# Sample attention: one block-diagonal score product per unit, and the mask added on VectorE from re-read rows

## The diff under test

The bf16 product that put the mask into PSUM (a 0/1 matrix that picks stream `b`'s 16 mask rows for all 128 rows) is gone. The mask is written to memory once, during the prompt stage, and for each stream its 16 rows are read back eight-fold into a 128x2176 bf16 tile (544 KB), of which there are two. VectorE adds that tile while it takes the maximum. The two 64x64 score products of a chunk become one 128x128 product: the weights `q_u` hold the two heads' queries on the diagonal and zeros elsewhere. GpSimd clears `q_u` at the start and makes four copies for each stream in place of two.

```diff
+    def load_mask(self, sp, io, dst, b):
+        rows = io["mask_t"][DEC_T * b:DEC_T * (b + 1)]
+        sp.dma_start(dst[:, :], rows.unsqueeze(0).broadcast_to([2 * GROUP, DEC_T, A_KEYS])).then_inc(self.mask_in[b % 2], 16)
...
+            sp.wait_ge(mask_set, 1)
+            sp.dma_start(io["mask_t"], mask_s[:, :]).then_inc(mask_out, 16)
             sp.wait_ge(maxed, searched + 2)
             first.load(sp, io)
+            sp.wait_ge(mask_out, 16)
+            first.load_mask(sp, io, first.mask, 0)
...
+            def load(b):
+                if b == 1:
+                    first.load_mask(sp, io, masks[1], 1)
+                if b:
+                    for p in range(2):
+                        sp.wait_ge(qk_done, (b * 2 + (p - 1)) * NCHK)
+                        sp.dma_start(keys[:, p], io["cache_k"][b, p]).then_inc(keys_in[p], 16)
+                if b >= 2:
+                    sp.wait_ge(pv_done, b * 2 - 2)
+                    first.load_mask(sp, io, masks[b % 2], b)
+                sp.dma_start(vals[:, b % 2], io["cache_v"][b]).then_inc(vals_in[b % 2], 16)
+
+            for b in range(DEC_B):
+                load(b)
...
+            pool.memset(q_u[:, :, :, :, :], 0.0).then_inc(q_cleared, 1)
...
-                    pool.tensor_copy(q_u[:, p], q[:, GROUP * p:GROUP * (p + 1), :].rearrange("p g (b t) -> p g b t", t=DEC_T)[:, :, b, :])\
-                        .then_inc(q_set, 1)
+                    for half in range(2):
+                        rows = slice(half * HEAD_D, (half + 1) * HEAD_D)
+                        src = q[rows, GROUP * p:GROUP * (p + 1), :].rearrange("p g (b t) -> p g b t", t=DEC_T)[:, :, b, :]
+                        pool.tensor_copy(q_u[rows, p, half], src).then_inc(q_set, 1)
...
-                pe.matmul(out[:, 0:e - a], rows_of[:, b, :], mask_s[:, a:e], start=True, stop=False)
-                for half in range(2):
-                    rows = slice(half * HEAD_D, (half + 1) * HEAD_D)
-                    rhs = keys[rows, p, a:e] if c < NCHK - 1 else k_sb[rows, p, T_PROMPT:T]
-                    i = pe.matmul(out[rows, 0:e - a], q_u[rows, p].rearrange("p g t -> p (g t)"), rhs, start=False, stop=True)
-                i.then_inc(qk_done, 1)
+                rhs = keys[:, p, a:e] if c < NCHK - 1 else k_sb[:, p, T_PROMPT:T]
+                pe.matmul(out[:, 0:e - a], q_u[:, p].rearrange("p h g t -> p (h g t)"), rhs, start=True, stop=True).then_inc(qk_done, 1)
...
+                if c == 0 and p == 0:
+                    dve.wait_ge(mask_in[b % 2], 16 * (b // 2 + 1))
                 dve.wait_ge(qk_done, u * NCHK + c + 1)
                 if c == 0 and u >= 2:
                     dve.wait_ge(turned, (u - 1) * NCHK)
-                dve.tensor_scalar(probs[:, p, a:e], qk[c][:, 0:e - a], 0.0, None, ALU.add, ALU.max,
-                                  accum_out=part_max[:, p, c:c + 1]).then_inc(read, 1)
+                dve.tensor_tensor_reduce(out=probs[:, p, a:e], in0=qk[c][:, 0:e - a], in1=masks[b % 2][:, a:e], scale=1.0, scalar=-3e38,
+                                         op0=ALU.add, op1=ALU.max, accum_out=part_max[:, p, c:c + 1]).then_inc(read, 1)
```

More of the change, by code:

```diff
@@ L1248, in dsa_constants @@
     b_row = rows // DEC_T
-    spread_b = ((b_row[:, None, None] == np.arange(DEC_B)[None, :, None]) & (t_row[:, None, None] == t_row[None, None, :]))
     other = np.where(b_row[:, None] == np.arange(DEC_B)[None, :], 0.0, NEG)
-    bf = mybir.dt.np(BF16)
     r = np.arange(2 * GROUP)
@@ L1255, in dsa_constants @@
     return {"sel_half": sel_half, "own_head": own_head, "cos": np.concatenate([cos, cos]), "sin": np.concatenate([sin, sin]), "same_t": same_t,
-            "spread_b": spread_b.astype(bf), "other": other.astype(np.float32)}
+            "other": other.astype(np.float32)}
 def dsa_space(nc, env):
@@ L2068, in __init__ @@
         self.q = take("as_q", [P, QB, T_SAMPLE])
-        self.rows_of = take("as_rows_of", [P, DEC_B, P], BF16)
-        self.end = t_at["as_rows_of"] + 2 * DEC_B * P
+        self.mask = take("as_mask0", [P, A_KEYS], BF16)
+        self.end = t_at["as_mask0"] + 2 * A_KEYS
+        self.mask_in = [env["sem"](f"as_mask_in{n}") for n in range(2)]
         self.keys_in = [env["sem"](f"as_keys_in{n}") for n in range(2)]
         self.consts_in = env["sem"]("as_consts_in")
+    def load_mask(self, sp, io, dst, b):
+        rows = io["mask_t"][DEC_T * b:DEC_T * (b + 1)]
+        sp.dma_start(dst[:, :], rows.unsqueeze(0).broadcast_to([2 * GROUP, DEC_T, A_KEYS])).then_inc(self.mask_in[b % 2], 16)
     def load(self, sp, io):
@@ L2077, in load @@
         sp.dma_start(self.q[:, :, :], io["q_t"][:, :, T_PROMPT:T].rearrange("j p t -> p j t")).then_inc(self.consts_in, 16)
-        sp.dma_start(self.rows_of[:, :, :], io["spread_b"]).then_inc(self.consts_in, 16)
 def attend_prompt_phase(nc, env, x):
@@ L2144, in attend_prompt_phase @@
         first = env["sample_first"] = SampleFirst(nc, env)
+        mask_set, mask_out = sem("ap_mask_set"), sem("ap_mask_out")
         searched = 2 * blocks.index((SEARCHED[-1][0], 0))
@@ L2295, in finish_samples @@
                     dve.tensor_tensor(dst, spread(tail[:, :].unsqueeze(1), dst.shape), spread(other[:, :].unsqueeze(2), dst.shape),
-                                      ALU.add)
+                                      ALU.add).then_inc(mask_set, 1)
             FINISH_PARTS = 3 + Search.PARTS
@@ L2377, in attend_sample_phase @@
     io, const, sem, tick = env["io"], env["const"], env["sem"], env["tick"]
-    k_sb, v_sb, mask_s, o_t = env["k"], env["v"], env["mask_s"], env["o_t"]
+    k_sb, v_sb, o_t = env["k"], env["v"], env["o_t"]
     first = env["sample_first"]
-    keys, q, rows_of, keys_in, consts_in = first.keys, first.q, first.rows_of, first.keys_in, first.consts_in
+    keys, q, keys_in, mask_in, consts_in = first.keys, first.q, first.keys_in, first.mask_in, first.consts_in
     take = Space(nc, first.end, env["end"]).take
+    masks = first.mask, take("as_mask1", [P, A_KEYS], BF16)
     vals = take("as_vals", [P, 2, PAST // P, N_KV * HEAD_D])
     probs, probs_t = take("as_probs", [P, 2, A_KEYS]), take("as_probs_t", [P, A_KEYS])
-    q_u = take("as_q_u", [P, 2, GROUP, DEC_T])
+    q_u = take("as_q_u", [P, 2, 2, GROUP, DEC_T])
     chunks = pieces(A_KEYS)
@@ L2399, in attend_sample_phase @@
             sem("as_" + n) for n in ("q_set", "qk_done", "read", "exped", "turned", "turned_out", "pv_done", "o_out", "o_turned", "o_copied"))
-        maxed, x_back = sem("as_maxed"), sem("as_x_back")
+        maxed, x_back, q_cleared = sem("as_maxed"), sem("as_x_back"), sem("as_q_cleared")
         block = ctx.enter_context(nc.Block())
@@ L2426, in _ @@
         def _(pool):
-            pool.wait_ge(consts_in, 32)
+            pool.memset(q_u[:, :, :, :, :], 0.0).then_inc(q_cleared, 1)
+            pool.wait_ge(q_cleared, 1)
+            pool.wait_ge(consts_in, 16)
             def put_q(b):
@@ L2440, in _ @@
         def _(pe):
-            pe.wait_ge(consts_in, 32)
             def scores(u, c):
@@ L2446, in scores @@
                 if c == 0:
-                    pe.wait_ge(q_set, u + 1)
+                    pe.wait_ge(q_set, 2 * (u + 1))
                     pe.wait_ge(keys_in[p], 16 * (b + 1))
@@ L2533, in maxima @@
             def maxima(u, c):
-                p = u % 2
+                b, p = divmod(u, 2)
                 a, e = chunks[c]
+                if c == 0 and p == 0:
+                    dve.wait_ge(mask_in[b % 2], 16 * (b // 2 + 1))
                 dve.wait_ge(qk_done, u * NCHK + c + 1)
@@ L2791, in program @@
     io["q_t"] = nc.dram_tensor("q_t", (QB, P, T), F32, kind="Internal").ap()
+    io["mask_t"] = nc.dram_tensor("mask_t", (P, A_KEYS), BF16, kind="Internal").ap()
     io["x_keep"] = nc.dram_tensor("x_keep", (P, KB, T), F32, kind="Internal").ap()
```

## The program it belongs to

```python
logits = jnp.einsum('btkgd,btskd->btkgs', qg, kg, preferred_element_type=F32) * scale
logits = jnp.where(valid[:, :, None, None, :], logits, -jnp.inf)
p = jax.nn.softmax(logits, axis=-1).astype(vg.dtype)
o = jnp.einsum('btkgs,btskd->btkgd', p, vg)
```

## Where the time went without the edit

| what | before |
| --- | --- |
| time, median of 3 | 3590.3 us |
| profiled execution: its time, and its span | 3591.05 us, 3589.5 us |
| TensorE busy in the span | 3353.9 us (93%) |
| in the stretch 2470 to 2510 us: TensorE, VectorE, ScalarE busy | 39.41, 13.71, 16.03 us of 40 |
| granted TensorE clock in that stretch | 1.00 |
| mean of one VectorE copy with maximum, 128x512, from PSUM (L2539) | 692 ns, 64 times |
| mean of one VectorE product of two tensors, 128x512, one from PSUM (L2346) | 692 ns, 2 times |

### Profiler output for the unedited kernel

One profiled execution on the slowest core, in us unless ns is written; L12 is line 12 of the kernel. 1 busy time (PEld: TensorE's weight loads), 2 busy tenths in 40 slices (PEclk: granted clock), 3 DMA queues, 4 the chain that ended last, 5 costly groups with the idle time before them and its releaser, 6 DMA issues. The chain is left out here.

```text
span 3589.5 us, 50252 instructions
## 1 busy us (share of the span) xinstructions
PE 3353.9 (93%) x19636; PEld 3004.6 (84%) x19652; DVE 2121.7 (59%) x3935; ACT 1169.3 (33%) x1961; POOL 238.4 (7%) x349
## 2 busy tenths in 40 slices
PE   5999999989999999999789958999999999999997
PEld 4999999879999999998536934545598999999996
DVE  5676777755555555557787666643335555554556
ACT  4433333341111111123357766764423111111112
POOL 3000000010000000020000011000020000000002
PEclk8999999989999999999579968999999999999998
DMA  2111111111111111112012210114411111111111
GB/s 95 43 49 43 43 48 43 43 33 42 41 37 47 47 42 36 42 38 93 13 59 78 76 44 18 39 38 186 183 58 39 36 48 43 47 36 42 44 39 67
DMA packets 57358, 191.69 MB, mean 53 GB/s; under 512 B 7016, under 2 KB 23408, under 8 KB 52528
## 3 DMA queue, kind: packets, MB, share of 16 engines
q1 hardware_dynamic: 52992, 167.89, 14.2%
q0 software_dynamic: 4144, 20.71, 1.5%
HBM read 166.64 MB, written 21.93 MB: 53 GB/s over the span
## 5 line engine op out<-in xcount | busy, mean ns | idle before, releaser
L292 PE MATMUL ff1lin<-ff1h_hi,ff1w_hi 128*128 128x384 f32 x1056 | 354.7, 336 | 7.4 <-DVE ff1w_lo L286 6.0
L292 PE MATMUL ff0lin<-ff0h_hi,ff0w_hi 128*128 128x384 f32 x1056 | 353.8, 335 | 4.4 <-DVE ff0w_lo L286 4.4
L294 PE MATMUL ff1lin<-ff1h_hi,ff1w_lo 128*128 128x384 f32 x1056 | 353.9, 335 | 0.0
L293 PE MATMUL ff1lin<-ff1h_lo,ff1w_hi 128*128 128x384 f32 x1056 | 353.9, 335 | 0.0
L293 PE MATMUL ff0lin<-ff0h_lo,ff0w_hi 128*128 128x384 f32 x1056 | 353.3, 335 | 0.0
L294 PE MATMUL ff0lin<-ff0h_hi,ff0w_lo 128*128 128x384 f32 x1056 | 353.2, 335 | 0.0
L292 PE MATMUL hg_lin<-hg_h_hi,hg_w_hi 128*128 128x384 f32 x768 | 267.1, 348 | 15.2 <-POOL hg_h_lo L165 13.7
L293 PE MATMUL hg_lin<-hg_h_lo,hg_w_hi 128*128 128x384 f32 x768 | 259.8, 338 | 0.0
L294 PE MATMUL hg_lin<-hg_h_hi,hg_w_lo 128*128 128x384 f32 x768 | 259.5, 338 | 0.0
L292 PEld LDWEIGHTS ff1lin<-ff1h_hi,ff1w_hi 128*128 128x128 f32 x1056 | 199.1, 189 | 9.2 <-DVE ff1w_lo L286 6.6
L292 PEld LDWEIGHTS ff0lin<-ff0h_hi,ff0w_hi 128*128 128x128 f32 x1056 | 198.7, 188 | 4.8 <-DVE ff0w_lo L286 4.7
(11 more groups left out here) (429 smaller groups left out, 7503.6 us busy)
## 6 DMA issues: line engine op xcount, KB each, us to landing
ff_raw<-in_weights SPq DMA_DIRECT2D x132, 512.0 KB, 3.6
hg_raw<-in_weights SPq DMA_DIRECT2D x40, 512.0 KB, 3.6
as_keys<-in_cache_k SPq DMA_DIRECT2D x16, 1024.0 KB, 4.9
as_vals<-in_cache_v SPq DMA_DIRECT2D x8, 2048.0 KB, 9.9
se_keys<-in_cache_ki SPq DMA_DIRECT2D x8, 1024.0 KB, 4.9
pb_raw<-in_weights SPq DMA_DIRECT2D x12, 512.0 KB, 3.6
x<-in_x SPq DMA_DIRECT2D x3, 1536.0 KB, 7.2
x_keep<-x POOLq DMA_DIRECT2D x1, 4608.0 KB, 18.4
```

The source lines that it names most:

```text
L292: pe.matmul(out, w_hi, x_hi, start=start, stop=False)
L293: pe.matmul(out, w_hi, x_lo, start=False, stop=False)
L294: return pe.matmul(out, w_lo, x_hi, start=False, stop=stop)
```

## Timing with the edit

New time over old: 1.0067, so slower.

The kernel after the change takes 3613.15 us (median of 4, 3609.46 to 3614.61), against 3590.17 us before: a ratio of 1.0067, 95% interval 1.0054 to 1.0079. It is 23 us slower, where 18 us faster was forecast.

A forecast was written before the change was run, and what follows sets the result against it. The prediction took TensorE to bound the sample stage: 31 us saved there, less 12 us of new mask stalls and 1 us on GpSimd, a gain of 18 us, gave 3572 us, range 3559 to 3585.

The forecast's parts named there:

- The bound and the mechanism: Sample stage: TensorE, busy 39.41 of 40 us, sets the pace; a late mask delays VectorE's masked pass, scaling, TensorE's turned output.
- the landing of the mask: Mask loads from stream 2 on: 544 KB land near 6.5 us after issue, stalling six streams about 2 us each, 12 us.
- The named way to the other side: Eight-fold mask read uses few or shared DMA engines, lands after 11 us or later: 36 us stalls, 3596 us; slower 0.05.
- The saving: TensorE's score chunks: mask product and merged products save 0.42 us a chunk, some 1.9 us a unit, 31 us for 16.
- The VectorE and GpSimd terms: VectorE's masked pass costs 0.69 us like the one replaced, within idle time; GpSimd's clearing and four copies cost 1 us once.

## Review

### Why the prediction was wrong

**The bound and the mechanism were right.** The prediction held that TensorE sets the pace of the sample stage, that what leaves its program leaves the time, and that a late mask would stop VectorE's first masked pass, behind it the scaling, and behind that TensorE's turned output, for six streams. All of that is in the trace after: six waits of VectorE for the mask, and TensorE idle before the turned output, 39.4 us in these six.

**The step that failed is the landing of the mask.** The prediction scaled it by bytes: keys land 4.9 us after issue and 2048 KB more by 9.9 us, so 544 KB more should land near 6.5 us, a stall of 2 us in each of six streams, 12 us in all. It was used 11.4 us after its issue, TensorE idled 6.6 us a stream, and the six cost 52 us. The form of the load is the cause: its outermost dimension is 8, the eight-fold repeat. With the same bytes at the same place in the queue as 128 rows in one list, written to memory eight times beforehand, the load landed 6.0 us after its issue (median), TensorE's longest wait was 1.5 us, and the kernel took 3561.15 us, 52 us less: for that form the prediction's landing of 6.5 us would have held. The repeat itself is innocent: 8 blocks of different rows (masks that are not the streams' own) took 3610.84 us against 3613.15 us with repeated rows, 16 blocks 3578.36 against 3579.76 us. Fewer blocks were slower still, 3635.99 us with 4 and 3667.12 us with 2; with 2 blocks the wait ended in a stretch in which 0.13 of the 16 DMA engines were busy at 52 to 57 GB/s, about two engines, and with 4 blocks 0.27 to 0.33, about four to five.

The Trainium skill states the rule, in "DMA: Bandwidth & Descriptors", section "Rules for kernel authors": the slowest dimension of a DMA's patterns sets how many engines carry it, so that a leading repeat of c copies keeps the whole DMA on at most c engines. The runs agree for 2 blocks, and for 4 nearly, where the values stand in the same queue, by the shares above. For 8 blocks no row shows the number of engines, since the DMA share stands at 0.9 and above through most of the wait while as little as 150 to 191 GB/s move.

**The named way to the other side was the right one.** The prediction said that the mask might use few DMA engines and land after 11 us or later, and gave 3596 us for it. The landing came as said there, 11.4 us; that few engines carry the load is not shown for 8 blocks. A slower kernel had a chance of 0.05, which was too little, and the price was 17 us too low: the stalls cost 52 us and not 36, and the second stream added 8, of which a larger saving (39 us and not 31) gave 8 back.

**The stall costs more than its length.** While TensorE idles, its granted clock falls from 1.00 to 0.50, that is from 2.4 to 1.2 GHz, and the first product after the wait takes 1.92 us in place of 1.02. A stream takes 27.6 us, and 18.88 us where no mask is late; of the difference of 8.7 us, 6.6 are idle time and about 2.2 the slow clock (4.44 us after the wait for instructions that take 2.27 us one unit later). Six streams make 52 us. With a wait of 1.78 us, where the mask was one list of 128 rows, the clock stayed at 1.00.

**The second stream was left out of the sum.** Its mask is loaded early, behind the first values, and its first keys queue behind that: TensorE waited 5.4 us for them, again with a slow clock behind it. From the last transposes before this wait to the first ones after it TensorE took 13.3 us (2417.18 to 2430.47), and 4.8 us in the kernel with a single mask load (2418.11 to 2422.87): 8.5 us. With the 52 us this makes up the 61 us between the profiled spans of the two kernels (3613.1 and 3552.3 us). It is the form of the mask load here too: as one list of 128 rows at the same place it left no such wait.

**The saving was under-priced, and split wrongly.** The prediction had 0.42 us a chunk, 0.31 for the mask product and 0.12 for the merge. The chunk fell by 0.51 us, from 1.81 to 1.30: 0.21 by the mask (the kernel with the mask on VectorE and two half products: 3576.13 us) and 0.30 by the merge (the merge alone: 3568.67 us). The merge let the instructions around the product follow sooner as well: the mask product held TensorE for 0.21 us in place of 0.31, the product for 0.86 in place of 1.01, the transposes for 0.44 in place of 0.49. A stream fell from 23.7 to 18.88 us, 39 us for eight, where 31 were forecast. The Trainium skill says in "TensorEngine Tiling (Array Packing)", section "Key Properties", that a change of tiling mode drains TensorE. The trace fits, since from the transposes to half products it is 0.59 us (mask on VectorE) and from the transposes to a whole product 0.44, but no run here separates a drain from other costs.

**The VectorE and GpSimd terms held.** The prediction priced VectorE's masked pass like the one that it replaces, and GpSimd's clearing and copies at 1 us. The masked pass takes 690 ns (mean of 64) against 692, and with one mask load for the whole stage, stream 0's mask for all, the kernel took 3554.0 us, 39 to 40 us less than before (ratio 0.9891). That is what TensorE's program saves, so nothing else in the change costs time that can be seen.

The sum as measured: -39 us from TensorE's program, +52 from six late masks, +8 from the second stream (stream 1), 21 us, against 23 us between the medians. **The main cause of the slower time is that the mask load, in 8 blocks and asked for after a stream's second keys, lands 11.4 us after its issue and stops TensorE for 6.6 us in each of six streams;** with the same loads issued one unit earlier the kernel takes 3553.07 us, 1.2% less than before the change (ratio 0.9884, 0.9868 to 0.9901).

What stays open: why 8 blocks take as long as they do (6.5 us beyond the keys, where 128 rows in a list take 1.1), why 150 to 191 GB/s move at nearly full DMA share, where 431 to 442 move with 128 rows, and why 16 blocks still land about 1.4 us later than one list of 128 rows (7.4 and 7.7 us against 6.0 and 6.3). The profile has no rows by DMA engine.

### What to carry to other kernels

Price a DMA by its access pattern and not by its bytes: look at the outermost dimension first, and keep a small repeat out of it; here 128 rows in a list cost a fifth of the wait of 8 blocks of 16 (8.2 and 39.9 us). When a change moves work from an engine that is full to a load, ask for the load as early as its buffer is free, because here a late tile stopped the full engine for 6.6 us and then slowed it for 2.2. Products of half the array between products of the whole array can cost more than one whole product padded with zeros: here 0.30 us for each chunk of 512 keys.

### What the runs showed that was not expected

Fewer, longer blocks made the same 544 KB load slower: TensorE's waits before the turned output were 8.2 us in all with 128 rows, 15.4 to 16.9 with 16 blocks, 39.9 with 8, 63.8 with 4 and 85.3 with 2. Repeating rows eight times in a load cost nothing that could be measured. A load in few blocks also holds up what stands behind it: the values landed after 15.4 us behind 8 blocks, and after 10.3 us behind 128 rows.
